# Output-gate projections of the recurrence moved behind the first eight attention blocks of a two-layer hybrid step, and the recurrence's chunks placed in every other block

### What is the reference?

```python
def mixer_front(x, pos, w_in_l, g_mix, g_q, g_k, lb):
    h = rms_norm(x, g_mix)
    q, k, v, qi, ki, wi, qr, fr, ir, gr, ga, gb = split_columns(h @ w_in_l)
    ...
    f = lb + (1.0 - lb) * jax.nn.sigmoid(fr.astype(jnp.float32))
    rq = jax.nn.silu(qr).reshape(B, T, N_REC_HEADS, REC_KEY_DIM)
    rk = (1.0 - f).reshape(B, T, N_REC_HEADS, REC_KEY_DIM)
    ...

def prompt_attention_block(q, qi, wi, qpos, k, v, ki, top_k):
    sc = indexer_scores(qi, wi, ki)          # 8 index heads, relu, weighted
    _, idx = lax.top_k(sc, top_k)            # 128 keys of each prompt query
    return attend_selected(q, take_rows(k, idx), take_rows(v, idx), valid)

def gla_chunk(S0, q, k, v, logf):            # the recurrence, 4 heads of 128 x 128
    b = jnp.cumsum(logf, axis=1)
    ...
    o = einsum(scores, v) + einsum(q * exp(b), S0)
    S = exp(b_last) * S0 + einsum(k * exp(b_last - b), v)
    return o, S

def mixer_back(x, att, rec_o, gates, g_rec, w_pa_l, w_pb_l, w_o_l):
    gr, ga, gb = gates
    rec = rms_norm(rec_o, g_rec) * jax.nn.silu(gr)      # gr: the recurrence's output gates
    a = att @ w_pa_l
    b = rec @ w_pb_l
    return x + (jax.nn.sigmoid(ga) * a + jax.nn.sigmoid(gb) * b) @ w_o_l
```

### What does the change do?

The four units of the output gates (`UR`) leave the projection and are computed in sixteen pieces of 12 matmuls, two in each of attention blocks 0 to 7, into the second bank of `acc`. The selection work that stood behind projection units stands behind units three or four earlier, in 20 units where there were 24. The listing rounds of VectorE take a projection result every six rounds, not three. A block's transposes stand before the next `qk`, not behind it, and the blocks come in a new order, with the wide ones last. The chunks stand in blocks 8, 10, 12, 14 and 16, the rank-1 updates in two halves in blocks 9, 11, 13 and 15, in the recurrence's own buffers. Some buffers lie elsewhere, and the first two attention merge units stand before the sums of squares.

```diff
-    BEHIND = {7: ["new_flag", ("slots", 0), ("slots", 1)], 8: [("slots", 2), ("slots", 3)], 13: [("sel_turn", 0)],
...
-    MID = {19: "sel_rows", 21: "sel_probs"}
+    BEHIND = {4: ["new_flag", ("slots", 0), ("slots", 1)], 5: [("slots", 2), ("slots", 3)], 10: [("sel_turn", 0)],
...
+    MID = {16: "sel_rows", 18: "sel_probs"}
...
     for c in range(5):
         rec += [("decayed", c), ("rec_out", c), ("state", c)]
+        if c < 4:
+            rec += [("rank1", c, 0), ("rank1", c, 1)]
...
-    BLK = [(0, 0), (0, 1), (0, 2), (0, 4)] + [(n2, j) for j in range(3) for n2 in range(1, 4)] + [(n2, 3) for n2 in range(4)]
+    BLK = [(n2, j) for j in range(3) for n2 in range(4)] + [(0, 3), (1, 3), (2, 3), (0, 4), (3, 3)]
...
     for c in range(5):
-        PE_AMID[8 + c] = [("decayed", c)]
-        PE_BEHIND[8 + c] = [("rec_out", c), ("state", c)]
-        ACT_BEHIND[8 + c] = [("decayed", c)]
-        ACT_AHEAD[9 + c] = [("rec_out", c)]
-        DVE_BEHIND[8 + c] = [("state", c)]
+        n = 8 + 2 * c
+        PE_AMID[n] = [("decayed", c)]
+        PE_BEHIND[n] = [("rec_out", c), ("state", c)]
+        ACT_BEHIND[n] = [("decayed", c)]
+        ACT_BEHIND[n + 1] = [("rec_out", c)] + ACT_BEHIND.get(n + 1, [])
+        DVE_BEHIND[n + 1] = [("state", c)]
     for h in range(4):
...
+        n = 9 + 2 * h
+        DVE_BEHIND[n - 1] = [("v_blk", h)]
+        PE_AMID[n] = [("rank1", h, 0), ("rank1", h, 1)]
+        DVE_BEHIND[n] += [("sample_state", h, 0), ("sample_state", h, 1)]
+    GATE_STEPS = {(n, i): (n // 2, 4 * (n % 2) + 2 * i, 4 * (n % 2) + 2 * i + 2) for n in range(8) for i in range(2)}
+    for g in range(4):
+        DVE_AHEAD[2 * g + 2] = [("gate", g)] + DVE_AHEAD.get(2 * g + 2, [])
+    ACT_AHEAD.update({2: [("split", UR + 2)], 4: [("split", UR + 3)], 6: [("split", UP)], 8: [("split", UP + 1)]})
...
+                def late_gate(g, k_at, k_end):
+
+                    u = UR + g
+                    if k_at == 0:
+                        pe.wait_ge(lo_done, L * UNITS + u + 5)
+                        pe.wait_ge(taken[g % 2], L * (OUTS // 2) + (OR + g) // 2 + 1)
+                        pe.wait_ge(taken[1 - g % 2], L * (OUTS // 2) + (OR + g - 1) // 2 + 2)
+                    n = 3 * k_at
+                    for k in range(k_at, k_end):
+                        for w, part in ((w_hi, 0), (w_hi, 1), (w_lo, 0)):
+                            for half in range(2):
+                                mm = pe.matmul(acc[half][:, 1, 0:HT], w[g % 2][:, k, :],
+                                               normed[:, part, k, half * HT:(half + 1) * HT], start=n == 0, stop=n == 3 * KT - 1)
+                            n += 1
+                    if k_end == KT:
+                        mm.then_inc(unit_done, 1)
...
                 for block in range(STEPS):
                     rec_steps(PE_AHEAD.get(block, ()))
-                    if block + 2 < BLOCKS:
-                        qk(block + 2)
                     if block < BLOCKS:
                         turn(block, 0)
                         turn(block, 1)
+                    if block + 2 < BLOCKS:
+                        qk(block + 2)
+                    if (block, 0) in GATE_STEPS:
+                        late_gate(*GATE_STEPS[block, 0])
                     rec_steps(PE_AMID.get(block, ()))
                     if block < BLOCKS:
                         pv(block)
                     rec_steps(PE_BEHIND.get(block, ()))
+                    if (block, 1) in GATE_STEPS:
+                        late_gate(*GATE_STEPS[block, 1])
...
-                wait(pe, "s0_ready", L, 32, 32)
                 hold(pe)
+                wait(pe, "att_hi", L, 4, 4)
+                wait(pe, "att_lo", L, 4, 4)
+                hold(pe)
...
+                att_unit(0)
+                att_unit(1)
                 ps = begin("rec_sums")
...
-                rest_parts = [(rec_part, n) for n in range(8, 16)] + [(gate_part, n) for n in range(16)]
+                rest_parts = [(rec_part, n) for n in range(8, 12)] + [(gate_part, n) for n in range(16)]
...
-                    if r % 3 == 2 or r == 16:
+                    if r % 6 == 5 or r == 16:
                         next_part()
...
-                for n in range(10, 24):
-                    if n == 22:
+                for n in range(7, 20):
+                    if n == 18:
                         forget_gates()
-                    for r in range(done, done + (3 if n < 17 else 2 if n < 21 else 1)):
+                    for r in range(done, done + (3 if n < 13 else 2)):
                         top_round(r)
                         done += 1
...
+                def late_gate(g):
+
+                    wait_unit(vec, L, UR + g)
+                    for half in range(2):
+                        at = slice(half * HT, (half + 1) * HT)
+                        ins = TT(halves(B[:, 12 + g, at]), halves(acc[half][:, 1, 0:HT]), rnorm_kept[:, 2 * half:2 * half + 2, :],
+                                 ALU.mult)
+                    take(ins, OR + g)
```

More of the change, by code:

```diff
@@ L179, in build @@
     for c in range(5):
-        PE_AMID[8 + c] = [("decayed", c)]
-        PE_BEHIND[8 + c] = [("rec_out", c), ("state", c)]
-        ACT_BEHIND[8 + c] = [("decayed", c)]
-        ACT_AHEAD[9 + c] = [("rec_out", c)]
-        DVE_BEHIND[8 + c] = [("state", c)]
-    for h in range(4):
[L186 to L195, removed]
+        n = 8 + 2 * c
[4 more added lines that the diff above has]
+        DVE_BEHIND[n + 1] = [("state", c)]
+    for h in range(4):
+        n = 9 + 2 * h
[6 more added lines that the diff above has]
+    ACT_AHEAD.update({2: [("split", UR + 2)], 4: [("split", UR + 3)], 6: [("split", UP)], 8: [("split", UP + 1)]})
+    SAMPLE_OF = {10 + 2 * h: h for h in range(4)}
+    ACT_BEHIND[17] += ["att_hi"] + [("rec_square", h) for h in range(4)]
+    DVE_BEHIND[17] += ["att_lo"]
     items += ["rec_sums"] + [("rec_spread", h) for h in range(4)]
@@ L457, in scores_of, with scores_like @@
         def scores_of(block, s, lo, hi):
-            return E[:, s, lo:hi] if block % 2 else raw[2 + s][:, 4:8, :].rearrange("p k n -> p (k n)")[:, lo:hi]
+            if block % 2:
+                return E[:, s, lo:hi]
+            if hi - lo <= P:
+                return tok[:, lo // P, s * P:s * P + hi - lo]
+            return tok[:, lo // P:hi // P, s * P:s * P + P]
+        def scores_like(block, ap):
+            return ap if block % 2 or ap.shape[1] <= P else ap.rearrange("p (c t) -> p c t", t=P)
         def pv_tile():
@@ L479, in total @@
         def total(n, lo, hi):
-            return B[:, 4:8, lo:hi] if n == 0 else totals[:, :, TOTAL_AT[n] + lo:TOTAL_AT[n] + hi]
+            if n == 0:
+                return B[:, 4:8, lo:hi]
+            room, at, count = {1: (late_gates, 0, 264), 2: (late_gates, 1056, 132), 3: (spare, 0, 66), 4: (sel_pT, 0, 32),
+                               5: (spare, 264, 16), 6: (sel_pT, 128, 8)}[n]
+            return room[:, at:at + 4 * count].rearrange("p (h j) -> p h j", h=4)[:, :, lo:hi]
         class Order:
@@ L589, in _ @@
                     sync.sem_inc(raw_ready[n % 4], 16)
-                with sync.Fori(0, 4) as g:
+                with sync.Fori(0, 3) as g:
                     for i in range(4):
                         load(UB + g * 4 + i, UB // 4 + g, i, cols(t["w_in"], 1608 + g * 512 + i * P), KT)
[L593 to L619, removed]
                 wait_drained(sync, L, ("tokens", 4))
@@ L633, in _, with load_merge, gate_return @@
                         .then_inc(S["tok_stored"], 16)
+                with sync.Fori(0, 4) as g:
+                    for i in range(4):
+                        load(UC + g * 4 + i, UC // 4 + g, i,
+                             cols(t["w_in"], g * 256 + 3656 + (i % 2) * 1024 + (i // 2) * P), KT)
+                def load_merge(n):
+                    load(UP + n, UP // 4 + n // 4, n % 4, cols(t["w_pb"] if n >= KT else t["w_pa"], n % KT * P, 0, 4), 4)
+                for n in range(4):
+                    load(UR + n, UR // 4, n, cols(t["w_in"], 1608 + 3 * 512 + n * P), KT)
+                wait(sync, "mask_final", L, 1, 1)
+                hold(sync)
+                for r in range(1, 8):
+                    sync.dma_start(sc[16 * r:16 * r + 16, SC_AT[4]:SC_AT[4] + TP], sc[0:16, SC_AT[4]:SC_AT[4] + TP])\
+                        .then_inc(S["mask_copied"], 16)
+                def gate_return(e):
+                    sync.dma_start(normed[:, 1 - e, :, needed(L):].bitcast(f32),
+                                   gate_dram[:, :, e, needed(L):].rearrange("g p t -> p g t"))\
+                        .then_inc(S[f"gate_back{e}"], 16)
+                for n in range(4):
+                    load_merge(n)
+                for e in range(2):
+                    sync.wait_ge(S[f"gate_spilled{e}"], L * 128 + 128)
+                hold(sync)
                 for h in range(4):
                     if h < 2:
-                        wait_unit(sync, L, UC + 15)
```

(87 more changed lines are left out.)

85 lines of the change are left out of this document (43 added, 42 removed).

### What did one profiled run look like?

How to read it: one execution, slowest core, us unless ns; L and a number is a source line. 1 busy time by engine, 2 the same in 40 slices (tenths; PEclk the granted TensorE clock), 3 DMA queues, 4 the chain that set the end, 5 groups by cost and what they waited for, 6 DMA issues and landing times.

```text
span 2070.0 us, 39509 instructions
## 1 busy us (share of the span) xinstructions
PE 1959.2 (95%) x15316; PEld 1842.9 (89%) x15316; DVE 1143.2 (55%) x2158; ACT 729.1 (35%) x1129; POOL 756.2 (37%) x418
## 2 busy tenths in 40 slices
PE   6999999997899999999999999999888999999998
PEld 5888899885699999999998879998757999999998
DVE  4577788673466443045346787887634664412531
ACT  4343222443434333222333342234443344322222
POOL 2632357200044433443455323561001444444443
PEclk9999999998699999999999999999977999999999
DMA  6332245301142332332251322453112333233322
GB/s 161 95 90 72 72 114 172 105 26 59 43 139 81 92 91 77 97 91 80 77 160 54 93 62 72 130 158 91 47 52 82 105 89 91 85 91 100 93 75 86
DMA packets 310124, 188.81 MB, mean 91 GB/s; under 512 B 15992, under 2 KB 295768, under 8 KB 308976
## 3 DMA queue, kind: packets, MB, share of 16 engines
q1 hardware_dynamic: 300368, 160.31, 27.5%
q0 software_dynamic: 4224, 16.78, 2.4%
q10 hardware_dynamic: 5408, 10.03, 1.4%
HBM read 167.27 MB, written 17.97 MB: 89 GB/s over the span
## 4 chain that ended last, share of the span: by engine, by line
PE 79%; DVE 9%; issue 4%; ACT 3%; POOL 3%; DMA 0%; DVEq 0%; POOLq 0%; SPq 0%; ACTq 0%
PE acc L866 63%; PE work L825 3%; PE work L1259 2%; POOL w_lo L709 2%; PE acc L1175 1%; PE work L1207 1%; POOL k_sel L776 1%; PE work L1008 1%; DVE std L1936 1%; PE work L1289 1%; PE work L1073 1%; DVE sc L2137 1%; PE work L1111 1%; DVE mix L2586 1%; PE work L1313 1%
## 5 line engine op out<-in xcount | busy, mean ns | idle before, releaser
L709 POOL TENSOR_TENSOR w_lo<-raw,w_hi 128x1024 fp32r<-128x1024 f32 (+3 forms) x290 | 623.1, 2149 | 1195.5 <-ACT w_hi L1453 1190.9
L866 PE MATMUL acc<-normed,w_hi 128*128 128x268 f32 (+2 forms) x5568 | 944.1, 291 | 9.0 <-POOL w_lo L709 4.4
L866 PEld LDWEIGHTS acc<-normed,w_hi 128*128 128x128 f32 x5568 | 783.4, 190 | 35.0 <-issue 25.4
L1453 ACT ACTIVATE w_hi<-raw 128x1024 fp32r<-128x1024 f32 (+1 forms) x286 | 289.0, 1011 | 902.5 <-PE acc L866 902.4
L866 PE MATMUL acc<-normed,w_lo 128*128 128x268 f32 (+2 forms) x2784 | 578.1, 287 | 0.0
L866 PEld LDWEIGHTS acc<-normed,w_lo 128*128 128x128 f32 x2784 | 437.7, 190 | 0.1
L866 PE MATMUL acc<-hidden,w_hi 128*128 128x268 f32 (+1 forms) x1408 | 228.9, 284 | 0.0
L866 PEld LDWEIGHTS acc<-hidden,w_hi 128*128 128x128 f32 x1408 | 195.0, 188 | 0.0
L866 PE MATMUL acc<-hidden,w_lo 128*128 128x268 f32 (+1 forms) x704 | 142.9, 284 | 0.0
L2623 DVE TENSOR_TENSOR hidden<-act_f,hidden 128x536 f32 (+1 forms) x44 | 92.1, 2094 | 52.2 <-ACT hidden L1826 52.2
L2616 DVE TENSOR_TENSOR silu<-silu,rnorm 128x536 f32<-128x536 f32 (+1 forms) x44 | 83.5, 1898 | 59.2 <-ACT silu L1823 59.2
(11 more groups left out here) (346 smaller groups left out, 2685.1 us busy)
## 6 DMA issues: line engine op xcount, KB each, us to landing
raw<-in_w_in_dram SPq DMA_DIRECT2D x90, 512.0 KB, 3.9
raw<-in_w_gu_dram SPq DMA_DIRECT2D x88, 512.0 KB, 3.8
raw<-in_w_down_dram SPq DMA_DIRECT2D x32, 384.0 KB, 3.3
raw<-in_w_down_dram SPq DMA_DIRECT2D x32, 320.0 KB, 3.2
raw<-in_w_o_dram SPq DMA_DIRECT2D x16, 512.0 KB, 3.7
gate_scratch<-gate_out ACTq DMA_DIRECT2D x16, 268.0 KB, 3.1
normed<-gate_scratch SPq DMA_DIRECT2D x2, 2144.0 KB, 8.3
gate_scratch<-gate_out ACTq DMA_DIRECT2D x16, 260.0 KB, 3.3
```

The costliest lines, as they stand in the source:

```text
L709: pool.tensor_tensor(w_lo[s][:, 0:kt, :], raw[slot][:, 0:kt, :], w_hi[s][:, 0:kt, :].bitcast(f32), ALU.subtract).then_inc(lo_done, 1)
L866: mm = pe.matmul(acc[o][:, half, 0:count], w[s][:, k, :], mov[:, part, k0 + k, t0:t0 + count], start=start and n == 0, stop=stop and n == ...
L1453: act.activation(w_hi[slot % 2][:, 0:kt, :], raw[slot][:, 0:kt, :], ACT.Copy).then_inc(hi_done, 1)
```

### How fast was the old version?

| | before |
|---|---|
| median of three runs | 2075.29 us |
| the profiled execution's own time | 2073.06 us |
| its span in the profile | 2070.0 us |
| mean granted TensorE clock | 0.965 |
| TensorE matmul busy (PE) | 1959.2 us, 95% |
| VectorE (DVE) | 1143.2 us, 55% |
| ScalarE (ACT) | 729.1 us, 35% |
| GpSimd (POOL) | 756.2 us, 37% |
| chain that ended last | PE 79%, DVE 9%, issue 4%, ACT 3%, POOL 3% |

### What happened to the run time?

Run time went up by 1.7%.

The changed kernel took 2110.58 us (median of three runs, 2110.11 to 2112.89) against 2075.29 us before: the ratio is 1.0172, with a 95% interval of 1.0149 to 1.0195. It is 35 us slower, 1.7%, where 16 us faster was forecast.

The account below looks back on a forecast made before the run. TensorE was taken to bound the kernel nearly everywhere. The projection 12 us shorter, less an attention stage 4 us longer, gave about 8 us a layer, 16 us in all: 2059 us, range 2036 to 2081 us.

Parts of the forecast that it names:

- The projection becomes 12 us shorter a layer: Projection, each layer: four 5.94 us units leave (23.8 us), but the listing rounds shorten less, so 12 us shorter.
- The listing stretch shortens by 5 us, since VectorE becomes the limit: Projection's listing rounds: three units leave, but a take every six rounds makes about 9 us cycles; 5 us shorter, not 17.8.
- The gates find some 8 us of room in the first half of the stage and add about 17: Attention stage's first half: of 23.8 us of gate matmuls received, some 8 us at most fit; about 17 us longer.
- `qk` stops waiting behind VectorE, and the stage grows by about 4 us: Attention stage: about 11 of 17.0 us of `qk` waits in the second half come back; whole stage about 4 us longer.
- 17 less 11 less 2: Attention stage's sum: gates about 17 us longer, about 11 us of `qk` waits back, sums of squares 2 us back.
- The sums of squares behind two merge units save 2 us: Attention stage: placing the sums of squares behind two merge units gives back 2 us more.
- The strongest way to the other side: Stage's second half: wide blocks meet chunks, clock stays low, none of 11 us returns; listing slightly worse: 2083 us; no own chance.

### Why was the prediction wrong?

The forecast was 16 us faster, and the change made the kernel 35 us slower (2110.58 us against 2075.29 us).

**The main cause** is in the projection, not in the attention stage. With three pieces of side work there moved (the gathers of the sample's keys three weight tiles earlier, its probabilities handed over before the forget gates, its value products behind the last unit and not in it) and nothing else altered, the changed kernel took 2073.91 us, 1.0014 of the kernel before (0.9999 to 1.0029), where as it stood it was 1.0172: by the ratios, 33 us of the 36 us. In the kernel before that stretch had little for such edits to give: 1.7 us idle, at a clock of 0.99. The change moved TensorE's users of this work three or four units earlier, but left GpSimd's gathers at their weight tiles, put four forget-gate operations and one more round of VectorE ahead of the probabilities, and packed products that had stood in two units into one. In layer 0 TensorE then waits 5.1 us and 3.7 us, and its granted clock is 0.80 over the last 79.2 us of the projection, where it was 0.99.

Step by step:

- *The projection becomes 12 us shorter a layer.* This is the step that failed. It became 9.6 us longer in layer 0, by the start of block 0. The forecast priced the units that leave at 5.94 us each and the listing rounds apart, and took it that all else moves along. It never asked of each engine's own list whether producer and user kept their distance. Shown by single edits: gathers alone made three tiles earlier gave 10 us back by the ratios and 14 us by the medians (2096.44 us); made three tiles later in the kernel before they cost it 16 us (2087.54 us against 2071.34 us on the same chip); handing the probabilities over before the forget gates, on top of the early gathers, gave 16 to 17 us (2080.72 us); the packing alone cost the kernel before 0.24% (0.06% to 0.41%). With all three mended, block 0 of layer 0 started 9.7 us earlier than in the kernel before (390.58 us against 400.25 us), so near the 12 us that were forecast.
- *The listing stretch shortens by 5 us, since VectorE becomes the limit.* The mechanism was right and the sum was wrong: six takes (of a projection result by VectorE) 5.94 us apart that become three 9 us apart are 8.6 us less, not 5 us. In the traces the three took 26.0 us (232.49 to 258.47 us) and the six of the kernel before 35.8 us (233.11 to 268.86 us), and the slots' matmuls started 10.5 us earlier. TensorE ended up waiting there, 7.4 us, and came back at the low clock. What that wait costs was not tested alone; it stands in the mended kernel too.
- *The gates find some 8 us of room in the first half of the stage and add about 17.* Right: leaving out 44 of 48 of their matmuls saved 13.3 us a layer of the 21.5 us that they need alone, so 8 us were absorbed.
- *`qk` stops waiting behind VectorE, and the stage grows by about 4 us.* Right in the wait, 17.0 us of which fell to 0.3 us, and wrong in the sum. The 4 us were to hold all from block 0 to the first `mix`, the sums of squares with their 2 us among it: 17 less 11 less 2. That stretch grew by 9.6 us in layer 0 and by 12.7 us in layer 1. With the three pieces of side work mended it grew by 7.8 us in layer 0 of the profiled execution. That takes back most of the 9.7 us that the projection gave there, so that kernel is no faster than the kernel before. Which of three edits (the rank-1 results' buffers, the chunks' spread, the order of `qk`) ended the wait was not separated.
- *The sums of squares behind two merge units save 2 us.* Wrong in sign: from the last matmul of the blocks to the first `mix` it took 43.0 us (565.0 to 607.93 us), not 38.7 us (550.0 to 588.68 us). TensorE waits 4.1 us for VectorE's low parts ahead of the first merge unit, since the last chunk now ends in block 16, and VectorE makes the four gate products there, which it had made inside the blocks (3.61 us, from 585.19 us). Moving ScalarE's Silu behind the root gave nothing (2113.34 us), so that order is not the cause; the rest is argued from the traces, not tested.
- *The strongest way to the other side*, the low clock in the second half of the stage, was not the way it came. That half had 0.73 after, from 481.0 us on, against 0.75 before in the stretch from 460.0 us to the end of the blocks. The clock fell in the projection, where it had been 0.99 to 1.00.

### What carries over to other kernels?

When a step moves to an earlier unit, list for each engine where its producers and users stand, in units, before and after: a loop bound left as it was on one engine (here `11 <= n < 19` on GpSimd) can cost as much as the move hides (10 to 16 us against 16 us, in the two layers together). And treat a stretch of TensorE at full clock as something to lose: small matmuls packed tightly, with or without a short wait ahead of them, doubled the time of all matmuls for the next 20 to 30 us in some stretches here, so work taken out of such a stretch may lengthen it. When a change has several parts, price its dependence chains in the stretch that work leaves as carefully as in the one that receives it.

### What did the runs show of the hardware?

The granted clock fell from 1.00 to 0.5 with no wait ahead, in a stretch where PE counted as busy throughout. This was the kernel before the change, with all of the sample's value products put into the last projection unit: six 268-column matmuls, then eight of 4 columns, in turn (0.84 us and 0.79 us, then 1.55 us and 1.50 us). Busy time is thus no guard of the clock. The same order of work, with 260 columns in place of 268, held full speed in layer 1 of the same execution. Whether the 8 columns or something else made the difference is not shown. Single executions of that kernel ranged from 2066.4 to 2083.9 us, where the kernel before ranged from 2066.3 to 2077.1 us on the same chip. The Trainium skill, page "TensorE: Matmul & The Clock Gate", section "HAM oscillation — how this bites in real kernels", tells of the clock falling when TensorE idles between groups of matmuls. By that, the trace of the changed kernel agrees where TensorE came back from a 7.4 us wait with 16 matmuls in 4.02 us (the granted clock there was 0.50), against 2.13 us before, when the wait was 0.7 us; the fall without idle time is not in that section, and the measurement decides.

VectorE's 8-element copies in the listing rounds take 0.17 us, but some took up to 2.37 us. In order of time, DVE and POOL of the changed kernel:

```profile
251.62 0.17 DVE L2231 COPY lists<-top_pair 128x8 f32<-128x8 f32 x1
252.64 2.37 DVE L2231 COPY lists<-top_pair 128x8 f32<-128x8 f32 x1
```

```profile
252.58 2.40 POOL L720 TENSOR_TENSOR w_lo<-raw,w_hi 128x1024 fp32r<-128x1024 f32 x1 [4.49 <-ACT w_hi L1483]
```

The long copy starts just behind the start of GpSimd's subtraction and ends with it (252.64 + 2.37 = 255.01, 252.58 + 2.40 = 254.98). The long copies at 234.90, 240.02 and 246.69 us end with one too. The MAX8 and match operations of the same rounds kept their times. The Trainium skill, page "SBUF — State Buffer", section "Who interferes with whom", states that VectorE and GpSimd share one pair of ports as an exclusive lock; these rows agree, and no run here tested it.
